# A mixer whose steps are ordered per engine by a precomputed plan, with five rotating PSUM banks and one exponential per score pair

### What does this kernel compute?

```python
D_MODEL, BATCH, SEQ, CHUNK, HEAD_DIM, D_FF = 1024, 8, 2048, 64, 64, 2816
H_A, KV_A, BACK_A = 8, 2, 2     # mixer A: own chunk and 2 before, sinks, ALiBi
H_B, BACK_B = 8, 8              # mixer B: own chunk and 8 before, learned bias

def swiglu(h, w_gate, w_up, w_down):
    return (jax.nn.silu(h @ w_gate) * (h @ w_up)) @ w_down

def hybrid_mixer(h, w_in, b_in, sinks_a, rel_bias_b, g_grp_a, g_grp_b, w_out, b_out):
    qa, ka, va, qb, kb, vb = jnp.split(h @ w_in + b_in, SPLITS, axis=-1)
    ...
    oa = band_attention(qa, ka_band, va_band, bias_a, band_valid(n, BACK_A), sinks_a)
    ob = band_attention(qb, kb_band, vb_band, bias_b, band_valid(n, BACK_B), None)
    y = jnp.concatenate([rms_norm(oa, g_grp_a), rms_norm(ob, g_grp_b)], axis=-1)
    return y @ w_out + b_out

def sandwich(x, y_fn, g_pre, g_post, shift, scale, gate, weight):
    h = rms_norm(x, g_pre) * (1.0 + scale[:, None, :]) + shift[:, None, :]
    return x + weight * gate[:, None, :] * rms_norm(y_fn(h), g_post)
# reference: sandwich(swiglu, 0.5), sandwich(hybrid_mixer, 1.0), sandwich(swiglu, 0.5)
```

### Which lines change?

The table of slots is replaced by a `Plan`. It is computed on the host when the kernel is built: every step of the mixer has an engine, an assumed length, the steps it must follow, a rank, and the number of PSUM banks it needs; a small event loop places the steps and leaves one fixed order for each engine and the banks of each step. Banks 0 to 4 are one pool for scores (two neighbours), fills, parts and transposes; the value products accumulate in banks 5, 6 and 7. One exponential reads both banks of a score pair. A value product waits only for its exponential, up to five pairs behind. Of the 40 parts the last 14 are left for after the last score. All 11 pieces of the down weights are issued in the mixer, behind the last value product, where the plan's DMA queue is free; the later gate and up stage issues none.

```diff
-    PT = [R1b[:, 11264 + i * 512:11264 + (i + 1) * 512] for i in range(6)]
-    PT += [R2b[:, 18512 + i * 512:18512 + (i + 1) * 512] for i in range(4)]
+    PT = [R1b[:, 11264 + i * 1024:12288 + i * 1024] for i in range(3)]
+    PT += [R2b[:, 18512 + i * 1024:19536 + i * 1024] for i in range(2)]
...
+    LATE_PARTS = 14
...
-    class Mix:
+    LATE_PARTS = 14
+
+    class Plan:
...
-            early = [("proj", i, g, 1) for i in range(3) for g in range(4)] + [("proj", 4, 0, 1)]
-            early += [("va", 4, 5), ("va", 6, 7), ("vb", 4)]
-            mid = [("vb", t) for t in range(5, TPH)]
-            gus = [("part", g, jj, p) for g in range(NFIRST + 3) for jj in range(2) for p in range(2)]
...
+        def step(self, engine, name, length, after, rank=3, banks=0, frees=None):
+
+            self.info[name] = (engine, length, [a for a in after if a is not None], rank, banks, frees)
+            self.todo[engine].append(name)
...
+            for k, item in enumerate(items):
+                if k >= 3:
+                    step("pool", ("load", item), 0.7, [last[items[k - 3]]], 1)
+                    step("dma", ("landed", item), 5.5, [("load", item)])
+            for q in range(11):
+                step("pool", ("wd", q), 0.7, [("pv", n - 1)], 4)
+                step("dma", ("wdin", q), 2.8, [("wd", q)])
...
+            prev = None
+            for f in parts:
+                mods = [(w, m) for w in ("mod_a", "mod_d") for m in range(4)]
+                step("pe", f, 1.73, [("landed", item_of[f])] + mods, 3, 1)
+                g, jj, p = f[1:]
+                if p == 0:
+                    step("act", ("tanh", g, jj), 0.61, [f, prev], 1)
+                    step("dve", ("part_g", g, jj), 0.7, [("tanh", g, jj)], 1, 0, f)
+                else:
+                    step("dve", ("part_u", g, jj), 0.7, [f, ("part_g", g, jj)], 1, 0, f)
+                    prev = ("part_u", g, jj)
...
+            for s, (m, kind, ko) in enumerate(self.pairs):
+                need = []
+                if m >= 4:
+                    need += [("evac", 0 if kind == "A" else 1, g, 1) for g in range(4)]
+                if m + ko >= 4:
+                    need += [("evac", 4, 0, 1)] if kind == "A" else [("evac", 2, g, 1) for g in range(4)]
+                step("pe", ("score", s), 0.86, need, 2, 2)
+                step("act", ("exp", s), 1.06, [("score", s), ("pv", s - NPT) if s >= NPT else None], 0, 0, ("score", s))
+                need = [("exp", s)]
+                if m + ko >= 4:
+                    need.append(("evac", "va", (m + ko) // 2 * 2, (m + ko) // 2 * 2 + 1) if kind == "A" else ("evac", "vb", m + ko))
+                if s == first[m] and m:
+                    need.append(("fin", m - 1))
+                step("pe", ("pv", s), 0.29, need, 1)
             for m in range(TPH):
-                f = self.first[m + 1]
-                late = m == TPH - 1
-                for name, k in (("norm", 1), ("scale", 2), ("turn", 4 if late else 3), ("out0", 6 if late else 4), ("out1", 7 if late else 5),
-                                ("add", 9 if late else 7), ("pre", 10 if late else 8), ("back", 13 if late else 9)):
-                    self.step[name, m] = f + k
-            where = {v: k for k, v in self.step.items() if k[0] in ("out0", "out1")}
-            self.fills = []
-            s = 0
-            while early or mid or gus or s < self.n + 15:
-                row = []
-                if s in where:
-                    row.append((where[s][0], where[s][1]))
-                room = (2 if hf == 0 and s < self.first[4] else 1) - len(row)
-                while room > 0:
-                    if early:
-                        row.append(early.pop(0))
-                    elif mid and s >= self.first[4]:
-                        row.append(mid.pop(0))
-                    elif gus and s > self.step["back", 3]:
-                        row.append(gus.pop(0))
-                    room -= 1
-                if s == self.first[4] - 1:
-                    row += early
-                    early = []
-                self.fills.append(row)
-                s += 1
-            self.slots = len(self.fills)
-            n = 0
-            self.bank = {}
-            for s, row in enumerate(self.fills):
-                for fill in row + [("back", m) for m in range(TPH) if self.step["back", m] == s]:
-                    self.bank[fill] = (5, 6)[n % 2] if s < self.n else (5, 6, 0, 1)[n % 4]
-                    n += 1
-
-        def at_step(self, name, s):
-            return [m for m in range(TPH) if self.step[name, m] == s]
-
-    MIX = [Mix(0), Mix(1)]
-
-    def evac(hf, i, g, tb):
-        n = {0: 1, 1: 5, 2: 9, 4: 0}[i] + g + 13 * tb
-        return ("evac_a" if n % 2 == 0 else "evac_d"), hf, i, g, tb
+                step("dve", ("fin", m), 2.6, [("pv", first[m + 1] - 1), ("back", m - 2) if m >= 2 else None], 0)
+                step("act", ("onsq", m), 1.7, [("fin", m)], 1)
+                step("pool", ("onroot", m), 1.1, [("onsq", m)], 0)
+                step("dve", ("scale", m), 1.05, [("onroot", m), ("turn", m - 1) if m else None], 0)
+                step("pe", ("turn", m), 0.46, [("scale", m)], 0, 1)
+                step("dve", ("oht", m), 1.25, [("turn", m)], 0, 0, ("turn", m))
+                for hh in range(2):
+                    step("pe", ("out", m, hh), 1.95, [("oht", m)], 0, 1)
+                    step("act", ("osq", m, hh), 0.82, [("out", m, hh)], 0)
+                    step("dve", ("ogate", m, hh), 0.72, [("osq", m, hh)], 0, 0, ("out", m, hh))
+                step("pool", ("oroot", m), 1.4, [("osq", m, 1)], 0)
+                step("dve", ("oadd", m), 1.3, [("ogate", m, 1), ("oroot", m)], 0)
+                step("act", ("fsq", m), 1.28, [("oadd", m)], 1)
+                step("pool", ("froot", m), 1.1, [("fsq", m)], 0)
+                step("dve", ("pre", m), 0.78, [("froot", m)], 0)
+                step("pe", ("back", m), 0.46, [("pre", m)], 0, 2)
+                step("act", ("mod_a", m), 1.85, [("back", m)], 0, 0, ("back", m, "a"))
+                step("dve", ("mod_d", m), 1.38, [("back", m)], 0, 0, ("back", m, "d"))
...
+        def run(self):
+            info, n = self.info, self.n
+            end = {}
+            free_at = {e: 0.0 for e in self.todo}
+            hop = {"pe": 0.15, "act": 0.12, "dve": 0.12, "pool": 0.12, "dma": 1.5}
+            pool = {b: 0.0 for b in range(5)}
...
+            def choose(kind, banks):
+
+                idle = [b for b in sorted(pool) if pool[b] <= now + 1e-9]
+                if kind == "score":
+                    pairs = [[b, b + 1] for b in idle if b + 1 in idle]
+                    return min(pairs, key=lambda v: (v[0] % 2, max(pool[v[0]], pool[v[1]])), default=None)
+                if len(idle) < banks:
+                    return None
+                idle.sort(key=lambda b: ((b ^ 1) in idle and b < 4, pool[b]))
+                return sorted(idle[:banks])
+
+            def next_score():
+                return min([v[1] for v in self.todo["pe"] if v[0] == "score"], default=n)
+
+            def worth(engine, name, t):
+                rank = info[name][3]
+                if engine != "pe":
+                    return (rank + t, t)
+                s = next_score()
+                if name in self.fills:
+                    k = self.fills.index(name)
+                    behind = k < 13 and k + 1 < 14.0 * (s + 1) / self.first[4]
+                    return (1.5 if behind else 3, t)
+                if name in self.parts:
+                    k = self.parts.index(name)
+                    if parts_from[0] is None:
+                        parts_from[0] = s
+                    share = (s - parts_from[0]) / max(1, n - parts_from[0])
+                    behind = s < n and k < (len(self.parts) - LATE_PARTS) * share
+                    if s < n and k >= len(self.parts) - LATE_PARTS + 2:
+                        return None
+                    return (1.5 if behind else 3, t)
+                return (rank, t)
...
+                    if best is None:
+                        continue
+                    name = best[1]
+                    self.todo[engine].remove(name)
+                    self.order[engine].append(name)
+                    left -= 1
+                    _, length, _, _, banks, frees = info[name]
+                    end[name] = now + length
+                    free_at[engine] = now + length
+                    if banks:
+                        self.bank[name] = choose(name[0], banks)
+                        for b in self.bank[name]:
+                            pool[b] = 1e9
+                    if frees is not None:
+                        src = frees[:2] if frees[0] == "back" else frees
+                        got = self.bank[src]
+                        if frees[0] == "back":
+                            got = got[:1] if frees[2] == "d" else got[1:]
+                        for b in got:
```

(201 more changed lines are left out.)

177 lines of the change are left out of this document (102 added, 75 removed).

### Where does the old version spend its time?

The page is one execution under the profiler, slowest core; times in us unless marked ns, Lnnn a source line. Parts: engine busy times, 40 slices in busy tenths (PEclk is TensorE's granted clock), DMA queues, the critical chain, the costliest instruction groups (busy, mean ns, idle before and its releaser), DMA issues.

```text
span 1418.0 us, 20330 instructions; the slowest of 8 cores (1414.2 to 1418.0 us)
## 1 busy us (share of the span) xinstructions
PE 1278.1 (90%) x7361; PEld 606.1 (43%) x7501; DVE 515.4 (36%) x916; ACT 448.5 (32%) x904; POOL 197.2 (14%) x394
## 2 busy tenths in 40 slices
PE   2789899999788887999999999999978789699997
PEld 2344344444434433444444444444444344244443
DVE  2137428952444442212441121443243345212122
ACT  3241112334565521112431111333556564011101
POOL 3011103310111120102220000111011113000000
PEclk9999999999999998999999999999999899899999
DMA  9996999584321395883567666007231047949311
GB/s 174 189 185 109 170 158 167 100 148 68 81 46 31 57 157 100 142 164 112 162 174 138 113 110 105 1 1 134 46 61 31 1 61 124 158 68 163 53 60 59
DMA packets 32089, 148.16 MB, mean 104 GB/s; under 512 B 3274, under 2 KB 8567, under 8 KB 20344
## 3 DMA queue, kind: packets, MB, share of 16 engines
q0 software_dynamic: 26128, 129.64, 52.6%
q1 hardware_dynamic: 5864, 17.22, 3.5%
HBM read 258.36 MB, written 8.40 MB: 188 GB/s over the span
## 4 chain that ended last, share of the span: by engine, by line
PE 77%; DMA 9%; DVE 6%; issue 4%; ACT 2%; POOL 1%; DVEq 0%; ACTq 0%; another core or an unknown queue 0%; POOLq 0%
PE psall L428 21%; PE psall L409 15%; PE psall L404 15%; DMA RING<-w_gu 7%; PE psall L497 6%; PE psall L539 6%; PE psall L558 4%; PE psall L586 2%; DMA R<-w_adat 2%; PE psall L511 2%; PE psall L621 1%; PE psall L381 1%; DVE X L1151 1%; PE psall L597 1%; DVE HT L1145 1%
## 5 line engine op out<-in xcount | busy, mean ns | idle before, releaser
L428 PE MATMUL psall<-R 128*128 128x512 bf16 x1379 | 304.0, 379 | 1.5
L404 PE MATMUL psall<-HT,RING 128*128 128x512 bf16 x907 | 218.2, 381 | 8.4 <-DMA RING<-w_gu 5.4
L409 PE MATMUL psall<-HT,RING 128*128 128x512 bf16 x910 | 217.6, 379 | 1.0
L944 DVE TENSOR_TENSOR R<-SG,psall 128x512 bf16<-128x512 f32 x136 | 93.3, 687 | 331.2 <-PE psall L409 314.2
L428 PEld LDWEIGHTS psall<-R 128*128 128x128 bf16 x1408 | 137.1, 98 | 161.9
L732 ACT ACTIVATE SG<-psall 128x512 f32<-128x512 f32 x136 | 81.2, 597 | 362.9 <-PE psall L404 341.0
L539 PE MATMUL psall<-HT,RING 128*128 128x512 bf16 x622 | 155.1, 403 | 29.0 <-DMA RING<-w_gu 24.5
L404 PEld LDWEIGHTS psall<-HT,RING 128*128 128x128 bf16 x928 | 90.8, 98 | 117.2 <-issue 9.6
L409 PEld LDWEIGHTS psall<-HT,RING 128*128 128x128 bf16 x928 | 90.8, 98 | 109.6 <-issue 0.3
L850 ACT ACTIVATE R<-psall 128x512 bf16<-128x512 f32 x202 | 109.4, 595 | 56.6 <-PE psall L597 34.6
L539 PEld LDWEIGHTS psall<-HT,RING 128*128 128x128 bf16 x640 | 62.9, 102 | 109.6 <-issue 49.1
(11 more groups left out here) (141 smaller groups left out, 1092.0 us busy)
## 6 DMA issues: line engine op xcount, KB each, us to landing
RING<-w_gu POOLq DMA_DIRECT2D x53, 1024.0 KB, 10.1
R<-w_down POOLq DMA_DIRECT2D x44, 512.0 KB, 17.8
RING<-w_in POOLq DMA_DIRECT2D x10, 1024.0 KB, 8.7
RING<-w_adat POOLq DMA_DIRECT2D x8, 1024.0 KB, 12.9
out<-X SPq DMA_DIRECT2D x16, 512.0 KB, 2.6
R<-w_adat POOLq DMA_DIRECT2D x6, 1024.0 KB, 16.7
R<-w_gu POOLq DMA_DIRECT2D x5, 1024.0 KB, 71.6
X<-x POOLq DMA_DIRECT2D x8, 512.0 KB, 35.9
```

The source lines that it names most:

```text
L404: ins = e.matmul(PS[bG][:], lhsT=rb[:, k, jj * 128:(jj + 1) * 128], rhs=HT[:, k, tb * 512:(tb + 1) * 512], start=(k == 0), stop=(k == 7))
L409: ins = e.matmul(PS[bU][:], lhsT=rb[:, k, 256 + jj * 128:256 + (jj + 1) * 128], rhs=HT[:, k, tb * 512:(tb + 1) * 512], start=(k == 0), sto ...
L428: ins = e.matmul(PS[b0 + hh][:], lhsT=AT[:, t // 4, j, (t % 4) * 128:(t % 4 + 1) * 128], rhs=WD[:, j, hh * 512:(hh + 1) * 512], start=(j = ...
L944: e.tensor_tensor(out=AT[:, tb, g % 11 * 2 + jj, :], in0=SG[:, i % 2, :], in1=PS[(i % 3) * 2 + 1][:], op=ALU.mult).then_inc(*done("mul", h ...
```

### How fast was the old version?

| | |
|---|---|
| time, median of 3 | 1419.74 us |
| profiled execution, its own time | 1419.54 us |
| its span, slowest of 8 cores | 1418.0 us |
| TensorE busy | 1278.1 us (90%) |
| VectorE busy | 515.4 us (36%) |
| ScalarE busy | 448.5 us (32%) |
| GpSimd busy | 197.2 us (14%) |
| HBM traffic | 188 GB/s over the span |

### What was predicted before the run?

The prediction took TensorE to bound the kernel, with 78 us idle in two mixer stretches. Its terms, 20 + 18 + 4 + 12 - 6 = 48 us back, gave 1372 us, with a range of 1346 to 1404.

### What happened to the run time?

The edit saved 5.5% of the run time.

The changed kernel takes 1340.92 us (median of 4 runs, 1340.33 to 1342.07), against 1419.83 us before, measured beside it. The ratio is 0.9446, with a 95% interval of 0.943 to 0.9463: 78.9 us faster. Forecast was 48 us. In some executions the cores of one die run at a lower granted clock and the time is some per cent longer, whatever the kernel; they are left out of all ratios here.

A forecast was written before the change was run, and what follows sets the result against it.

The forecast's parts named there:

- Waits for the exponential: In the mixer, score products wait for the previous exponentials, 11.5 and 15.2 us; five rotating banks return 20 of 27 us.
- Waits of the parts for weights: Behind the attention, feed-forward parts wait for weights, 11.5 and 13.0 us; starting parts and down weights earlier returns 18 of 24.5.
- short waits: In the two mixer stretches, the other 27 us of TensorE's 78 us idle, of which 4 us come back.
- Clock: In the mixer, the low granted clock stands in slices with much idle time; denser work returns about 12 of 31 us.
- New waits: In the mixer, a fixed order from assumed durations blocks an engine, costing 6 us.
- The way to slower: Assumed order misses the real one; 80 of 101 score pairs stall 1.2 us, 96 us, about 1462 us; chance slower 0.09.

### Why was the prediction right on the direction and too small in size?

The forecast was 1372 us, 48 us less than before, with a range down to 1346; 1340.9 us lie below it. The change gained 78.9 us, and its main cause is double.

First, 47 us: planned orders with rotating score banks closed TensorE's gaps in the attention (the stretch from the first to the last score of each half). With the plan, but with 28 parts left for after the last score, about as before the change, the kernel takes 1376.1 us (ratio 0.9671). TensorE then idles 4.8 and 9.5 us in the two attentions in place of 22.9 and 25.4, and its clock there is 1.00 in place of 0.97 and 0.93. The second pair of banks is what that needs: with the scores kept to one pair, the changed kernel takes 1382.0 and 1384.7 us, 39 us more by its ratio, and its waits for the exponential are again 26.7 us.

Second, 32 us: 13 parts of each half moved out of the tail (from the last score to the last part), which weight transfers bound. With those parts back in it the two tails are 45.2 and 39.3 us longer, as TensorE waits for weights and then runs at the lower clock; the attentions are only 21.9 and 22.5 us shorter, by the parts' own work, and the stage behind the first tail is 7.6 us shorter. Moved in the old kernel alone, without plan or banks, 11 parts a half also bring 32 us (1391.2 us, ratio 0.9776). These two gains add; plan and banks can't be taken apart so.

By stretches, both halves together, the time from last score to last part fell from 153.3 to 68.8 us. The attention kept its length (342.5 and 339.8 us), since the closed gaps and the work of the moved parts happen to be about equal.

The forecast named both mechanisms. Its terms can be set beside the stretches from the first score to the first down product of each half, in which TensorE's idle time fell from 80.2 to 20.9 us and its busy time from 583.3 to 563.7 us, for the same work (3943 and 3940 weight loads). The trace of before lacks about 2% of the matmul records, so a few us could belong to the other side.

- Waits for the exponential: forecast 20 us back, by a second pair of banks, measured 21.5 (26.7 to 5.2 us). Right, mechanism and size.
- Waits of the parts for weights: forecast 18 us back, measured 20.6 (24.5 to 3.9 us). Right. The forecast took the DMA share of the attention as near 0; it was 0.27 and 0.24, and with the parts moved in 0.39 and 0.33.
- "The other 27 us of the 78 idle are short waits, of which I expect 4 back." This step failed. Some 29 us of other idle time (80.2 - 26.7 - 24.5) became some 7 us (20.9 - 5.2 - 3.9 - 5.1): 22 us back. The forecast gave no reason for the 4. The largest group of them, waits of the output projections for HT, their transposed input, fell from 8.0 to 1.6 us (rows below). The value products' waits for drained accumulators, 2.9 us before, no longer appear. These are gaps like the others: the planned order puts ready work between a step and its successor. It closes them even with the scores on one pair of banks and the parts left late: of 43.9 us idle in the two attentions only some 3 us are then not for the exponential, against 21.6 us before the change.
- Clock: forecast 12 us back, measured 19.6 us less busy time for the same work. The direction was right, the size was off. The missing share of clock, stretch by stretch, fell from 31.4 to 5.5 us, nearly all of it; that sum counts idle time too, where a low clock costs nothing. The forecast also read its row wrong: from 520 to 530 us, with 5.3 us of work in 10, the granted clock is 0.98 and not 0.83. Idle time and lost clock do not stand in the same place there: while TensorE waits, from 525 to 529 us, the clock is 1.00, and from 529.4 to 533.5 us, behind the wait, it is 0.58.
- New waits: forecast 6 us, from a fixed order that blocks an engine; measured 5.1 us, a gate product that waits for w_gu in the stage behind the tail. That the sizes agree is luck: the cause is not a missed order but the down weights. With 3 of the 11 pieces issued later, as before the change, the kernel takes 1336.6 us, and the wait is gone.

The sum 21.5 + 20.6 + 22 + 19.6 - 5.1 is 78.6 us. Two terms explain most of the miss of 31 us: 18 us of short waits and 8 us of clock. The waits of the output projections for HT, whole span (us in total, times, longest), before:

```profile
PE psall L558 <- DVE HT L1145: 8.0, 11, 0.8
```

and after the change:

```profile
PE psall L722 <- DVE HT L1297: 1.6, 3, 0.8
```

Why the clock came back is to be seen in the old trace, in its timeline (start, length, line, operation, in brackets the idle time before it). First the score waits 3.37 us for an exponential, then eight products of 512 columns run:

```profile
387.47 0.58 PE L586 MATMUL psall<-EB,IDENTB 128*128 128x512 bf16 x1 [3.37 <-ACT R L850]
387.98 0.61 PE L597 MATMUL psall<-R 64*128 64x128 bf16 x8
388.53 3.59 PE L558 MATMUL psall<-R,HT 128*128 128x512 bf16 x8
```

Eight such products took 3.59 us here, and 1.90 us at 410 us. From 388.5 to 392.1 us the granted clock is 0.50, the lower of the two levels (1.2 GHz for 2.4); before the wait it was 1.00. So a wait of 3.4 us cost at least another 1.7 us behind it. The same stands in the old tail, after waits of 4.7 and 4.2 us for weights, where 32 products took 8.75 us; in the changed kernel's tail they take 7.07 us. The Trainium skill, page "TensorE: Matmul & The Clock Gate", section "HAM oscillation — how this bites in real kernels", describes this pattern: waits between short bursts, and each burst starts cold. The trace agrees, by these rows. In the changed kernel the attention has few such gaps, and its clock is 1.00. The changed kernel's one new wait, in the stage behind the tail, shows the pattern again, with eight products that took 1.89 us at 530 us:

```profile
545.54 3.57 PE L568 MATMUL psall<-HT,RING 128*128 128x512 bf16 x8 [5.06 <-DMA RING<-w_gu]
```

With 3 pieces of the down weights issued later, this wait of 5.1 us is gone and its stretch is 7.8 us shorter (91.6 to 83.8 us).

The way to slower that the forecast named, stalls of a fixed order at most score pairs, did not come: seven waits for the exponential are left over 101 pairs, 5.2 us in all. But it is not far away: the planned kernel without the moved parts and without the second pair of banks took 1441.2 us, more than the kernel before, with 41.0 us of waits for exponentials and 50.1 us for weights. Nor did the fused exponential earn anything that shows: with two operations per pair the kernel took 1345.3 us, a ratio of 0.946 against 0.9446.

What stays open: why taking away both the moved parts and the second pair costs 25 us more than the two single costs together. Most of it lies in the attention, where few parts are left to fill the waits; this and the down weights issued ahead of gate and up weights are argued from the trace, not taken apart. Whether the fused exponential matters with a single pair of banks was not tried. Within the plan, the order itself was not separated from the room that a value product has to run up to five pairs behind its score. Whether the plan needs step lengths as good as these was not tested.

### What carries over to other kernels?

When one stretch is bound by transfers and its neighbour has mostly idle DMA engines (a share of 0.24 to 0.27 here), move ready work over the border even if the neighbour grows by all of it: here 13 parts cost 22 us in place of 39 to 45, and the 32 us came in the old kernel as in the new one. A planned order closes gaps only as far as buffers let work run ahead; with one pair of score banks the waits for the exponential came back (26.7 us, and 41.0 us where the parts were late too). When idle time is estimated, count all of it as one pool, small waits included, and add the clock lost behind the long ones.

### What did the runs show of the hardware that was not expected?

Closing gaps returned nearly all of the missing clock: the median granted clock of the dies rose from 0.974 and 0.977 to 0.996 and 0.995, though the tail's DMA engines were fuller than before (0.98 in both halves, 0.79 before). Full transfer engines alone did not lower it: in the first half's tail they go with a clock of 1.00 now, and in the old tail, where TensorE had waits, with 0.93. In the second half's tail, where one wait of 3.5 us is left, it is 0.95.

One exponential over two banks (1024 columns) takes 1022 ns, one of 512 columns 599 ns. But two of 512 in a row take only 1.06 us together (107.5 us for 101 pairs), so that the fusion saves ScalarE 0.06 us a pair.
